# Turning gathered tokens and expert activations by 32x32 blocks on VectorE in a mixture-of-experts kernel

**Profiler page.** The page is one execution under the profiler, slowest core; times in us unless marked ns, Lnnn a source line. Parts: engine busy times, 40 slices in busy tenths (PEclk is TensorE's granted clock), DMA queues, the critical chain, the costliest instruction groups (busy, mean ns, idle before and its releaser), DMA issues.

```text
span 3020.8 us, 62259 instructions
## 1 busy us (share of the span) xinstructions
PE 2945.9 (98%) x28162; PEld 1803.7 (60%) x28162; DVE 1208.5 (40%) x2528; ACT 662.0 (22%) x1321; POOL 3.0 (0%) x7
## 2 busy tenths in 40 slices
PE   8999999999999999999999999989999999999997
PEld 3479957444767888864589777873333333333332
DVE  4777564445545444246786444431111010111101
ACT  3333311544322111013243216520000000000000
POOL 0000000000000000000000000000000000000000
PEclk9999999999999999999999999989999999999998
DMA  7100043111332433231000442458998989989994
GB/s 281 56 3 4 4 153 134 55 61 59 112 102 93 140 112 86 77 125 71 30 4 4 154 147 85 146 213 328 397 352 347 410 339 360 392 340 397 356 361 190
DMA packets 188781, 534.46 MB, mean 177 GB/s; under 512 B 6112, under 2 KB 80096, under 8 KB 171104
## 3 DMA queue, kind: packets, MB, share of 16 engines
q1 hardware_dynamic: 187440, 526.21, 46.7%
q0 software_dynamic: 1072, 4.19, 0.4%
HBM read 528.29 MB, written 2.10 MB: 176 GB/s over the span
## 4 chain that ended last, share of the span: by engine, by line
PE 93%; DVE 4%; DMA 1%; ACT 1%; issue 1%; SPq 0%; DVEq 0%; ACTq 0%
PE bank L572 62%; PE bank L711 12%; PE bank L830 10%; PE bank L1348 8%; PE bank L1211 1%; PE bank L1526 1%; DMA WR<-in_low_first 1%; DVE RS L2580 0%; ACT ar L1659 0%; DVE WR L2476 0%; DVE RS L2371 0%; DVE AT L2167 0%; DVE HT L2159 0%; DVE WR L2458 0%; DVE AT L2154 0%
## 5 line engine op out<-in xcount | busy, mean ns | idle before, releaser
L572 PE MATMUL bank<-AT,WR 128*128 128x512 f32 (+1 forms) x1408 | 523.1, 521 | 6.0 <-ACT AT L1659 3.7
L1659 ACT ACTIVATE ar<-bank 128x256 f32<-128x256 f32 (+2 forms) x360 | 168.4, 471 | 1611.7 <-PE bank L572 1135.8
L572 PE MATMUL bank<-WR,ar 128*32 128x512 f32 (+1 forms) x4464 | 446.4, 555 | 0.7 <-DVE ar L2907 0.7
L572 PE MATMUL bank<-ar 128*32 128x512 f32 (+6 forms) x3990 | 432.0, 510 | 8.6 <-ACT ar L1659 5.8
L572 PEld LDWEIGHTS bank<-AT,WR 128*128 128x128 f32 x1408 | 262.7, 192 | 216.2 <-issue 201.4
L572 PEld LDWEIGHTS bank<-ar 128*32 128x32 f32 (+3 forms) x3990 | 174.9, 124 | 244.4 <-issue 233.4
L572 PEld LDWEIGHTS bank<-WR,ar 128*32 128x32 f32 x4464 | 142.1, 110 | 282.6 <-issue 281.5
L830 PE MATMUL bank<-WR 64*64 64x64 f32 (+1 forms) x5952 | 196.9, 220 | 4.6 <-DVE WR L2458 2.2
L830 PEld LDWEIGHTS bank<-WR 64*64 64x64 f32 (+1 forms) x5952 | 183.7, 135 | 24.5 <-issue 15.1
L1659 ACT ACTIVATE WR<-bank 128x512 f32<-128x512 f32 (+1 forms) x224 | 130.0, 594 | 284.5 <-PE bank L830 219.8
L572 PE MATMUL bank<-AT,ar 128*32 128x512 f32 (+1 forms) x1456 | 151.6, 562 | 12.6 <-ACT AT L1659 12.6
(11 more groups left out here) (366 smaller groups left out, 3345.8 us busy)
## 6 DMA issues: line engine op xcount, KB each, us to landing
WR<-in_moe_w_down SPq DMA_DIRECT2D x27, 2048.0 KB, 13.7
WR<-in_ada_w SPq DMA_DIRECT2D x20, 2048.0 KB, 8.2
ar<-in_moe_w_down SPq DMA_DIRECT2D x20, 2048.0 KB, 13.2
WR<-in_w_in SPq DMA_DIRECT2D x18, 2048.0 KB, 8.7
WR<-in_moe_w_gate SPq DMA_DIRECT2D x18, 2048.0 KB, 14.0
WR<-in_moe_w_up SPq DMA_DIRECT2D x15, 2048.0 KB, 13.0
WR<-in_moe_w_up SPq DMA_DIRECT2D x18, 1536.0 KB, 7.8
WR<-in_moe_w_gate SPq DMA_DIRECT2D x15, 1536.0 KB, 8.0
```

Of the source, the lines that this page charges most:

```text
L572: return pe.matmul(o, lhsT, rhs, start=first, stop=last)
L1659: return act.activation(out, in_, func, **k)
```

**Timings so far.**

| what | before |
|---|---|
| time, median of 3 runs | 3022.17 us (3021.87 to 3023.19) |
| the profiled execution: span | 3020.8 us |
| TensorE matmul (PE) busy | 2945.9 us (98%), 28162 instructions |
| TensorE weight load (PEld) busy | 1803.7 us (60%) |
| VectorE (DVE) busy | 1208.5 us (40%) |
| ScalarE (ACT) busy | 662.0 us (22%) |
| HBM read | 528.29 MB, 176 GB/s over the span |
| chain that ended last, by engine | PE 93%, DVE 4%, DMA 1%, ACT 1%, issue 1% |

**Task.**

```python
def moe_swiglu(h, router_w, w_gate, w_up, w_down):
    logits = (h @ router_w).astype(jnp.float32)
    top_v, top_i = lax.top_k(logits, TOP_K)
    top_w = jax.nn.softmax(top_v, axis=-1)
    ...
    def run(args):                       # one block of an expert's tokens
        tb, wb, e = args
        xb = h[tb]                       # gather
        hid = jax.nn.silu(xb @ w_gate[e]) * (xb @ w_up[e])
        return (hid @ w_down[e]) * wb[:, None].astype(h.dtype)
    ...
    return jnp.zeros_like(h).at[tok].add(yb.reshape(P, D))
```

**Modification.** The gather has the one-hot matrix as its stationary operand, 32 tokens at a time, and streams the tokens' features, so its result has tokens on partitions; VectorE transposes it in 32x32 blocks into `XE` and then adds the shift in one instruction. The inner activations `hidm` are transposed by VectorE in 32x32 blocks too, and the transposes on TensorE and their copies are gone. So that the features stand on the right partitions after a transpose within blocks of 32, gate and up stream weight columns in runs of 32 with gaps of 96 between them, and the rows of the down weights are grouped in another order in the chunks (runs of 4 KB as before). The sizes of the gate, up and down products and the bytes loaded stay.

```diff
-        hidT = area(10880, 7, 128 * NB)
-        XE = ar[:, 13568:15104].rearrange("p (i k t) -> p i k t", i=2, k=KT)
+        hidT = (area(10880, NB, WIDE[0]), area(12416, NB, WIDE[1]))
+        XE = ar[:, 13568:15104].rearrange("p (i t k s) -> p i t k s", i=2, t=NB, k=KT)
...
-                            chunk(rows.rearrange("(g c p) n -> p c g n", g=4, p=128)[:, c, :, :], to=expert_chunks)
+                            chunk(rows.rearrange("(c g p) n -> p c g n", g=4, p=128)[:, c, :, :], to=expert_chunks)
...   gather (TensorE)
-                    for k4 in range(2):
+                    for n in range(2):
                         bank = S.claim()
                         pe.wait_ge(S.free, S.due)
-                        for k in range(4):
+                        for t in ((0, 1), (2,))[n]:
+                            at = 256 * (t % 2)
                             for b in range(2):
-                                c = 128 * (4 * k4 + k)
-                                last = mm(bank[:, CAP * k:CAP * k + CAP], Atok[:, b, c:c + 128],
-                                          Psel[:, e % 2, b, :], b == 0, b == 1)
+                                rows = Atok[:, b, :].rearrange("p (k g i) -> p g k i", g=4, i=32)
+                                for g in range(4):
+                                    last = mm(bank[32 * g:32 * g + 32, at:at + 256].rearrange("p (k i) -> p k i", i=32),
+                                              Psel[:, e % 2, b, 32 * t:32 * t + 32], rows[:, g, :, :], b == 0, b == 1)
...   hidden_turned (TensorE) is taken out, with its calls in beside and down
-                    for t in range(NB):
-                        last = pe.transpose(bank[:, 128 * t:128 * t + 128], hidm[s_][:, t, 128 * c_:128 * c_ + 128], eye)
...   hidden (gate and up)
+                            cols = w[:, k % 2, :].rearrange("p (j g i) -> p g j i", g=4, i=32)
                             for t in range(NB):
                                 for g in range(4):
-                                    last = mm(three[t][32 * g:32 * g + 32, 0:n], XE[:, e % 2, k, 32 * t:32 * t + 32],
-                                              w[:, k % 2, n * g:n * g + n], k == 0, k == KT - 1)
+                                    last = mm(three[t][32 * g:32 * g + 32, 0:n].rearrange("p (j i) -> p j i", i=32),
+                                              XE[:, e % 2, t, k, :], cols[:, g, :, :], k == 0, k == KT - 1)
...   down
-                        pe.wait_ge(S.free, S.jobs[("hidden", p, e, c)])
+                        s_, j = (0, 4 * c) if c < 4 else (1, 4 * c - 16)
+                        if c in (0, 4):
+                            pe.wait_ge(turned_in, 2 * NB * (first + e) + NB * s_ + NB)
...
-                                last = mm(ys[0][32 * q:32 * q + 32, :], hidT[:, c, x:x + 32],
+                                last = mm(ys[0][32 * q:32 * q + 32, :], hidT[s_][:, t, x:x + 32],
...   gathered (VectorE)
-                    for k4 in range(2):
-                        bank = full(S, ("gather", p, e, k4))
-                        TT(XE[:, e % 2, 4 * k4:4 * k4 + 4, :], bank[:, 0:4 * CAP].rearrange("p (k t) -> p k t", k=4),
-                           mods[:, 24 + 4 * k4:28 + 4 * k4, 1:2].to_broadcast([128, 4, CAP]), ALU.add).then_inc(S.free, 1)
+                    x = XE[:, e % 2, :, :, :]
+                    for n in range(2):
+                        bank = full(S, ("gather", p, e, n))
+                        for t in ((0, 1), (2,))[n]:
+                            ins = dve.transpose(x[:, t, :, :].rearrange("p k s -> p (k s)"), bank[:, 256 * (t % 2):256 * (t % 2) + 256])
+                        ins.then_inc(S.free, 1)
+                    dve.wait_ge(S.free, S.jobs[("gather", p, e, 1)])
+                    TT(x, x, mods[:, 24:32, 1:2].unsqueeze(1).to_broadcast([128, NB, KT, 32]), ALU.add).then_inc(gathered_in[p > 0], 1)
...   hidden_kept (VectorE) becomes hidden_turned
-                def hidden_kept(e, c):
-                    bank = full(S, ("hidden", p, e, c))
-                    dve.tensor_copy(hidT[:, c, :], bank[:, 0:128 * NB]).then_inc(S.free, 1)
+                def hidden_turned(e, s_):
+                    up = (V_, A)[e % 2]
+                    for t in range(NB):
+                        dve.wait_ge(up.free, up.jobs[("up", p, e, s_, t)])
+                        dve.transpose(hidT[s_][:, t, :], hidm[s_][:, t, :]).then_inc(hidden_in[p > 0], 1)
```

More of the change, by code:

```diff
@@ L414, in trunk @@
         used = [sem("expert_weights_used"), sem("overflow_weights_used")]
+        gathered_in = [sem("expert_tokens_gathered"), sem("overflow_tokens_gathered")]
+        hidden_in = [sem("expert_hidden_turned"), sem("overflow_hidden_turned")]
         w_in = [sem(f"weights_in_{i}") for i in range(SLOTS)]
@@ L1496, in gather @@
                     pe.wait_ge(to_pe_v, seen(to_pe_v))
-                    for k4 in range(2):
+                    for n in range(2):
                         bank = S.claim()
                         pe.wait_ge(S.free, S.due)
-                        for k in range(4):
+                        for t in ((0, 1), (2,))[n]:
+                            at = 256 * (t % 2)
                             for b in range(2):
-                                c = 128 * (4 * k4 + k)
-                                last = mm(bank[:, CAP * k:CAP * k + CAP], Atok[:, b, c:c + 128],
-                                          Psel[:, e % 2, b, :], b == 0, b == 1)
+                                rows = Atok[:, b, :].rearrange("p (k g i) -> p g k i", g=4, i=32)
+                                for g in range(4):
+                                    last = mm(bank[32 * g:32 * g + 32, at:at + 256].rearrange("p (k i) -> p k i", i=32),
+                                              Psel[:, e % 2, b, 32 * t:32 * t + 32], rows[:, g, :, :], b == 0, b == 1)
                         last.then_inc(S.full, 1)
-                        S.done(("gather", p, e, k4))
+                        S.done(("gather", p, e, n))
                 def weights_turned(e):
@@ L1517, in weights_turned @@
                     S.done(("pwt", p, e))
[L1519 to L1524, removed]
-                    for t in range(NB):
-                        last = pe.transpose(bank[:, 128 * t:128 * t + 128], hidm[s_][:, t, 128 * c_:128 * c_ + 128], eye)
-                    last.then_inc(S.full, 1)
-                    S.done(("hidden", p, e, c))
                 def combine(e, piece):
@@ L1556, in beside @@
                         weights_turned(e)
-                    if (name, s_) == ("gate", 1) and c in (1, 2):
-                        hidden_turned(e, 2 * c - 2)
-                        hidden_turned(e, 2 * c - 1)
                 def hidden(e, name, s_, ring):
@@ L1596, in down @@
                         w = W.arrive().rearrange("p (g n) -> p g n", g=4)
-                        pe.wait_ge(S.free, S.jobs[("hidden", p, e, c)])
+                        s_, j = (0, 4 * c) if c < 4 else (1, 4 * c - 16)
+                        if c in (0, 4):
+                            pe.wait_ge(turned_in, 2 * NB * (first + e) + NB * s_ + NB)
                         for g in range(4):
+                            x = 32 * (j + g)
                             for q in range(4):
                                 t, h = q % 2, q // 2
-                                x = 128 * t + 32 * g
-                                last = mm(ys[0][32 * q:32 * q + 32, :], hidT[:, c, x:x + 32],
+                                last = mm(ys[0][32 * q:32 * q + 32, :], hidT[s_][:, t, x:x + 32],
                                           w[:, g, 512 * h:512 * h + 512], (c, g) == (0, 0), (c, g) == (6, 3))
@@ L1608, in down @@
                                 g, h = 2 * g2 + q % 2, q // 2
-                                x = 256 + 32 * g
-                                last = mm(ys[1][32 * q:32 * q + 32, :], hidT[:, c, x:x + 32],
+                                x = 32 * (j + g)
+                                last = mm(ys[1][32 * q:32 * q + 32, :], hidT[s_][:, 2, x:x + 32],
                                           w[:, g, 512 * h:512 * h + 512], (c, g2) == (0, 0), (c, g2) == (6, 1))
@@ L1618, in down @@
                             W.release(ring)
[L1619 to L1623, removed]
                 own_used = [len([0 for s_, _ in W.released if s_ is used])]
+                first = NE * max(0, p - 1)
+                tokens_in, turned_in = gathered_in[p > 0], hidden_in[p > 0]
                 gather(0)
@@ L1628, in experts @@
                     gate, up = (A, V_) if e % 2 == 0 else (V_, A)
-                    pe.wait_ge(S.free, S.jobs[("gather", p, e, 1)])
+                    pe.wait_ge(tokens_in, first + e + 1)
                     for s_ in range(2):
@@ L2002, in experts @@
                     for s_ in range(2):
-                        if e:
-                            act.wait_ge(S.full, S.jobs[("hidden", p, e - 1, (3, 6)[s_])])
```

(6 more changed lines are left out.)

**Predicted.** TensorE, busy throughout the experts, was taken to set the end. 23 us (transposes) + 5 (gather) - 1 (first gather) = 27 us less, 2995 us; with a little more for switching, 2993 us, range 2984 to 3005 us.

**Effect.** Run time went down by 1.3%.

| | before | after |
|---|---|---|
| time, median of 4 runs each | 3022.68 us (3021.87 to 3023.44) | 2983.21 us (2982.80 to 2988.84) |
| ratio, with its 95% interval | | 0.9872 (0.9860 to 0.9884) |
| span of the profiled execution | 3020.8 us | 2987.0 us |
| PE busy | 2945.9 us | 2910.5 us |

The change takes 39.5 us off, 1.3%. The profiled execution of the changed kernel was its longest of four, 2988.84 us, and its experts begin 4.96 us later than before, ahead of all that the change touches; so stretches within the experts are compared by their length, and not by the spans.

What follows compares the result with a forecast made beforehand.

Steps and rivals of the forecast that it cites:

- The transposes themselves: Inner activations' transposes leave TensorE's queue: three sixes at 0.81 us and one three at 0.48 us, 2.9 us an expert, 23 us in all.
- The switch between 128-column and 32-column work: On TensorE: if switching between the two widths also costs time, a little more gain, 2993 us in place of 2995 us.
- The gather: Each expert's gather on TensorE: 48 records at 0.067 us, 3.2 us in place of 3.8 us; 0.6 us less, 5 us in all.
- The first gather: Only the first expert's gather is waited for: three VectorE transposes and one addition replace the last addition, perhaps 1 us more, once.
- The weights still arrive: DMA engines deliver the same bytes in about 3% less time, some 380 GB/s at 0.97; a few us may return as waits.
- VectorE's transposes hide: Those of the inner features' second part are wanted only at down's fifth chunk, about 21 us later, so they cost nothing.
- The way to a slower kernel, weight columns in runs of 32: In gate and up: gapped weight columns read a tenth slower, 59 us more against 28 saved, about 3052 us; slower kernel 0.08.

**Why the prediction had the direction right and the gain too small.**

The main cause of the gain is the one that was forecast: TensorE sets the end throughout the experts, busy without a break in both kernels, and work left its queue: a steady expert took 120.39 us and takes 115.66 us. The measured gain is 39.5 us, the forecast one was 29 us (2993 us, 2984 to 3005); the time fell just below the range. 38.1 us of the gain are accounted for: 27.5 us from the activations (8 x 3.44), 9.0 us from the steady gathers (7 x 1.29) and 1.6 us from the first gather. The rest, 1.4 us, is no more than runs of one kernel differ. Of the 10.5 us that the forecast missed, 4.0 lie in the steady gathers, 2.6 in the first gather, 2.2 in the switches at the transposes, 0.3 in the transposes' own rows, and 1.4 are that rest.

- **The transposes themselves: right.** The prediction summed the chain's rows of the transposes to 2.9 us an expert, 23 us in all. With the new gather in both, a kernel whose activations are still turned by TensorE takes 119.10 us an expert and the changed one 115.66 us: 3.44 us. The rows give 3 x 0.81 + 0.48 = 2.91 us of it.
- **The switch between 128-column and 32-column work: mis-sized. This step failed.** The prediction said that switching might cost "a little more" and took 2 us for it, as a guess. At the transposes alone it measured 4.2 us beyond their rows: the missing 0.53 us of an expert are four switches of 0.13 us, and they lie in the matmuls ahead of the transposes: 48 of them took 4.00 us with a batch of transposes behind them, and 3.87 us without. Adding 21 idle transposes to the changed kernel tells the price by itself: in one batch 2.58 us an expert, each alone 8.32 us. About 0.11 us is the transpose and about 0.29 us the switch there and back. A part of that was to be read beforehand, as six transposes took 0.81 us and three 0.48 us: the line through the two leaves 0.15 us for none. The Trainium skill, "TensorEngine Tiling (Array Packing)", Tiling Modes, Key Properties, says that a change of the tiling mode, as against a change of tile alone, drains TensorE. The traces here agree that the change costs time, 0.13 us ahead of a batch and 0.15 us in it. That a drain is what takes it, and not the first wide load of a stationary operand, no run here separates.
- **The gather: mis-sized, the largest part of the miss.** The prediction priced the new one by other matmuls of 256 columns, 0.067 us a record, and so saved 0.6 us an expert, 5 us in all. It saves 1.29 us an expert, 9.0 us over the seven steady gathers: 48 records take 2.59 us, 0.054 us each, where 32 records of the old form took 3.74 us, and the matmuls ahead of it take 5.15 in place of 5.26 us. The row of 0.067 us came from four batches of 16 records, three of them between 128-column matmuls. One of the three, and the granted clock of its stretch (start:end, length, PE busy, clock, DMA share, GB/s):

```profile
1998.07 1.08 PE L572 MATMUL bank<-ar 128*32 128x256 f32 x16
1999.08 7.17 PE L572 MATMUL bank<-HT,WR 128*128 128x256 f32 x32
...
1995.00:2000.00 5.00, 5.00 (x35) 1.00 0.85 281
```

The clock was full, as in the gathers of the experts. From start to start the batch takes 1.01 us, where 16 records at 0.054 us are 0.86 us. The 0.15 us between them is as much as the line through the batches of transposes leaves for none, and the busy time of 1.08 us also counts the end of the last record, which runs into the next group. So the row held the price of a switch, and the new gather, which stands between 32-column matmuls, does not pay it; this is read from the rows, and no run tested it. With the old gather put back alone the kernel took 10.7 us more (9.6 us by the gains over the kernel before, which was 1.1 us slower in that comparison), with the new one alone 9.3 us less than before.
- **The first gather: the sign was wrong.** Forecast was 1 us more for VectorE's three transposes. VectorE's part did grow by 0.9 us. TensorE's part fell from 6.63 to 4.13 us, together 1.6 us less. A part of that is luck with the clock: in its first 2 us the first gather ran at a granted clock of 0.50, the level of 1.2 GHz, in both kernels, but over its whole length the mean was 0.56 before and 0.68 after. In the two kernels with idle transposes the new form ran at 0.50 throughout and took 5.39 us; the gain there is 1.2 us on TensorE and 0.4 us in all. In the kernel before, TensorE had been busy for 8.2 of the 13.7 us ahead of it, at 0.50.
- **The weights still arrive: right.** Forecast were 380 GB/s at a share of 0.97; measured 377 GB/s at 0.95. From 2046 to 2963 us the trace has no wait of TensorE's matmuls.
- **VectorE's transposes hide: right.** Those of the activations take 0.68 us for 512 columns and 0.55 us for 384, six for each expert, and nothing of TensorE's waits for them. They are hardly new work for VectorE: 48 of them take 27.0 us, and the 56 copies out of TensorE's banks that they replace took 29.0 us.
- **The way to a slower kernel, weight columns in runs of 32: it did not happen.** 96 records of 384 columns took 7.73 us in one run of columns and 7.74 us in runs of 32 with gaps; 96 of 512 columns took 10.32 and 10.33 us.

**What to carry to other kernels.**

Where TensorE is busy throughout, price what you take from it by the step from one start to the next in its timeline, with the neighbours, and not by the instruction's own rows: four small batches of transposes cost 18% more than they showed, and lone ones would have cost three and a half times as much as those in a batch (0.40 against 0.116 us). Where batches of two sizes stand in a profile, fit a line; what is left at none is the part of the switch's price that lies in the batch (0.15 us here), and the rest lies in the matmuls ahead of it (0.13 us). Work of one tile shape belongs together. Before a row's rate is carried to another place, look in the timeline at how its records stand, in how long a batch and between what neighbours: 0.067 us a record in batches of 16 between wider tiles was 0.054 us in a batch of 48 among its own kind.

**What the runs showed of the hardware that was not expected.**

- A float32 transpose of 128x128 between column-tiled matmuls costs about 0.11 us in a batch and about 0.40 us alone, at the full granted clock.
- Ordinary matmuls on 128 columns cost the column-tiled matmuls ahead of them about as much as transposes do: 48 records of 512 columns took 5.26 us ahead of the old gather, and 5.15 us ahead of the new one on 32 columns.
- Moving columns read in runs of 32 elements with gaps of 96 stream as fast as whole runs of 384 or 512 (7.74 and 7.73 us, 10.33 and 10.32 us).
- VectorE's transposes are no faster than TensorE's in a batch: 0.68 us for 128x512 in blocks of 32x32 is 0.17 us for each 128 columns, against 0.116 us of TensorE's queue in a batch of 21. A lone one costs TensorE 0.40 us. The Trainium skill, "VectorE: DVE Perf Modes", The three transpose paths, gives 311 ns on VectorE, in 32x32 blocks only, and 390 ns on TensorE for 128x128 in bfloat16. These traces have no bfloat16 and no transpose of that size on VectorE. For the float32 sizes here the order hangs on the neighbours, and the gain comes from work that left TensorE's queue, not from a faster transpose.
